# Time steps' bank emptied behind the first convolution, memory keys scaled two slots later, step polynomial on GpSimd

## The edit

The values' store no longer stands behind the keys' store; the keys' store moves behind the load of `z` slot 0. On DVE the scaling of the keys moves from behind convolution 0 to turn 2, behind the split of `xbcb` slot 3 and ahead of convolution 2; `icnt` and `pool_bs` move into the `q` stage. ACT's `exps` move from turn 2 to turn 1. DVE keeps of the polynomial only the sum `den` and its reciprocal; everything behind that, with the scaled max as two instructions in place of one, moves to POOL, and DVE waits for `a_t` before its first use of `dt_t`.

```diff
--- before.py
+++ after.py
@@ -448,10 +448,11 @@
                     if s.n0 + slot == 7:
                         sp.dma_start(X[:], xT_d).then_inc(s_in, 16)
                     if s.name == "xbcb" and slot == 3:
+                        all_taken(sp, st["xbca"].j0)
+                        sp.dma_start(mem_kv[1], V0[:]).then_inc(s_spill, 16)
+                    if s.name == "z" and slot == 0:
                         sp.wait_ge(q("kT.done"), nth("kT.done", 1))
                         sp.dma_start(mem_kv[0], kT[:]).then_inc(s_spill, 16)
-                        all_taken(sp, st["xbca"].j0)
-                        sp.dma_start(mem_kv[1], V0[:]).then_inc(s_spill, 16)
             for ft in range(KC):
                 sp.wait_ge(q("final"), ft + 1)
                 sp.dma_start(out_d[:, ft, :], T8[:, ft, :]).then_inc(s_out, 16)
@@ -1327,7 +1328,7 @@
                 splits_to(z.n0 + slot + AHEAD)
                 result(z, slot)
                 if slot == 0:
-                    act.wait_ge(s_spill, 32)
+                    act.wait_ge(s_spill, 16)
                 act_(Zs[:, :, slot * 256:(slot + 1) * 256], tiles2(G[(z.j0 + slot) % 2]), ACT.Silu)\
                     .then_inc(s_ev[(z.j0 + slot) % 2], 1)
 
@@ -1351,7 +1352,7 @@
                     f0 = 2 * xbc_slot(turn - 1)
                     conv_silu(f0, 2 * turn - 1)
                     conv_silu(f0 + 1, 2 * turn)
-                if turn == 2:
+                if turn == 1:
                     exps()
             conv_silu(6, 11)
             conv_silu(7, 12)
@@ -1363,7 +1364,7 @@
                 t, fh = divmod(b, 2)
                 act.wait_ge(q("ssm.xtr"), b + 1)
                 if b == 0:
-                    act.wait_ge(s_spill, 16)
+                    act.wait_ge(s_spill, 32)
                 act_(XsT[:, t, fh * 512:(fh + 1) * 512], T[b % 2][:, :], ACT.Copy).then_inc(q("ssm.xt"), 1)
                 if b == 1:
                     z_silu(1)
@@ -1951,15 +1952,6 @@
                     last.then_inc(q("ssm.cv"), 1)
 
             convolution(0)
-            dve.wait_ge(q("mem.rb"), nth("mem.rb", 1))
-            own(v.tensor_copy(R[:], O[0][:, 0:S]))
-            all_taken(dve, st["xv0"].j0)
-            v.tensor_tensor(kT[:], kT[:], bc(R[:].unsqueeze(1), [P, KC, S]), ALU.mult).then_inc(q("kT.done"), 1)
-            dve.wait_ge(q("consts"), 2)
-            own(v.reciprocal(icnt[:], icnt[:]))
-            own(v.tensor_tensor(pool_bs[:], par[:, COL["pool_b"]:COL["pool_b"] + 8],
-                                par[:, COL["pool_s"]:COL["pool_s"] + 8], ALU.mult))
-
             s = st["dtf"]
             splits_to(st["xbcb"].n0 + 1)
             dve.wait_ge(q("dtf.rb"), nth("dtf.rb", 1))
@@ -1971,37 +1963,24 @@
             v.tensor_scalar(tok["v"][:, :, 16:32], tok["v"][:, :, 16:32], -1.0, None, ALU.mult).then_inc(q("ssm.v"), 1)
             def steps_begun():
                 dve.wait_ge(q("ssm.exp"), 2)
-
                 own(v.tensor_scalar(tok["den"][:], tok["e"][:], 2.0, None, ALU.add))
-                own(v.reciprocal(tok["y"][:], tok["den"][:]))
-                own(v.tensor_tensor(tok["y"][:], tok["y"][:], tok["e"][:], ALU.mult))
-                own(v.tensor_tensor(tok["y2"][:], tok["y"][:], tok["y"][:], ALU.mult))
-                own(v.tensor_scalar(tok["poly"][:], tok["y2"][:], 2.0 / 17, 2.0 / 15, ALU.mult, ALU.add))
-                for k in (13, 11, 9):
-                    own(v.tensor_tensor(tok["poly"][:], tok["poly"][:], tok["y2"][:], ALU.mult))
-                    own(v.tensor_scalar(tok["poly"][:], tok["poly"][:], 2.0 / k, None, ALU.add))
-
-            def steps_and_gates():
-                for k in (7, 5, 3, 1):
-                    own(v.tensor_tensor(tok["poly"][:], tok["poly"][:], tok["y2"][:], ALU.mult))
-                    own(v.tensor_scalar(tok["poly"][:], tok["poly"][:], 2.0 / k, None, ALU.add))
-                own(v.tensor_tensor(tok["poly"][:], tok["poly"][:], tok["y"][:], ALU.mult))
-                own(v.scalar_tensor_tensor(tok["sp"][:], tok["v"][:], 0.0, tok["poly"][:], ALU.max, ALU.add))
-                own(v.tensor_copy(dt_t[:], tok["sp"][:, :, 0:16]))
-                own(v.tensor_scalar(negA[:], negA[:], -1.0, None, ALU.mult))
-                v.tensor_tensor(a_t[:], dt_t[:], bc(negA[:].unsqueeze(1), [P, 2, H]), ALU.mult).then_inc(q("ssm.a"), 1)
-
+                v.reciprocal(tok["y"][:], tok["den"][:]).then_inc(q("ssm.exp"), 1)
+
+            def memory_keys():
+                dve.wait_ge(q("mem.rb"), nth("mem.rb", 1))
+                own(v.tensor_copy(R[:], O[0][:, 0:S]))
+                all_taken(dve, st["xv0"].j0)
+                v.tensor_tensor(kT[:], kT[:], bc(R[:].unsqueeze(1), [P, KC, S]), ALU.mult).then_inc(q("kT.done"), 1)
 
             s = st["xbcb"]
             for turn in range(1, 6):
                 if turn < 5:
                     splits_to(s.n0 + turn - 1 + AHEAD)
+                if turn == 2:
+                    memory_keys()
                 convolution(turn)
                 if turn == 2:
                     steps_begun()
-                if turn == 3:
-                    splits_to(s.n0 + 3 + AHEAD)
-                    steps_and_gates()
 
 
             splits_to(s.n0 + s.slots - 1 + AHEAD)
@@ -2009,6 +1988,7 @@
             dve.wait_ge(q("ssm.cb"), 1)
             v.tensor_tensor(CB[:], O[0][:, :].rearrange("p (k c) -> p k c", k=4), bc(U[:].unsqueeze(1), [P, 4, P]),
                             ALU.mult).then_inc(q("ssm.cbm"), 1)
+            dve.wait_ge(q("ssm.a"), 1)
             for b in range(4):
                 t, fh = divmod(b, 2)
                 if b < 3:
@@ -2057,6 +2037,11 @@
                     splits_to(min(st[name].n0 + slot + AHEAD, st["wouta"].n0))
                     if mods[0] < 18:
                         modulation()
+                    if name == "q" and slot == 0:
+                        dve.wait_ge(q("consts"), 2)
+                        own(v.reciprocal(icnt[:], icnt[:]))
+                        own(v.tensor_tensor(pool_bs[:], par[:, COL["pool_b"]:COL["pool_b"] + 8],
+                                            par[:, COL["pool_s"]:COL["pool_s"] + 8], ALU.mult))
                     if name == "k" and slot == 0:
                         v.tensor_tensor(memN[:], memN[:], bc(R[:].unsqueeze(1), [P, KC, S]), ALU.mult)\
                             .then_inc(q("memN.done"), 1)
@@ -2425,6 +2410,22 @@
             g_.nop().then_inc(q("ssm.pad"), 1)
 
 
+            def steps_and_gates():
+                pool.wait_ge(q("ssm.exp"), 3)
+                own(g_.tensor_tensor(tok["y"][:], tok["y"][:], tok["e"][:], ALU.mult))
+                own(g_.tensor_tensor(tok["y2"][:], tok["y"][:], tok["y"][:], ALU.mult))
+                own(g_.tensor_scalar(tok["poly"][:], tok["y2"][:], 2.0 / 17, 2.0 / 15, ALU.mult, ALU.add))
+                for k in (13, 11, 9, 7, 5, 3, 1):
+                    own(g_.tensor_tensor(tok["poly"][:], tok["poly"][:], tok["y2"][:], ALU.mult))
+                    own(g_.tensor_scalar(tok["poly"][:], tok["poly"][:], 2.0 / k, None, ALU.add))
+                own(g_.tensor_tensor(tok["poly"][:], tok["poly"][:], tok["y"][:], ALU.mult))
+                own(g_.tensor_scalar(tok["mag"][:], tok["v"][:], 0.0, None, ALU.max))
+                own(g_.tensor_tensor(tok["sp"][:], tok["mag"][:], tok["poly"][:], ALU.add))
+                own(g_.tensor_copy(dt_t[:], tok["sp"][:, :, 0:16]))
+                own(g_.tensor_scalar(negA[:], negA[:], -1.0, None, ALU.mult))
+                g_.tensor_tensor(a_t[:], dt_t[:], bc(negA[:].unsqueeze(1), [P, 2, H]), ALU.mult).then_inc(q("ssm.a"), 1)
+
+            steps_and_gates()
             pool.wait_ge(q("ssm.a"), 1)
             pool.wait_ge(q("ssm.cv"), 12)
             for u in range(8):
```

## What the kernel has to compute

```python
h = layer_norm/modulation of x                      # 256 x 1024
z, xBC, dt, q, k, v, f = split(h @ w_in)            # one wide projection
xBC = silu(causal_depthwise_conv(xBC, width 4))     # 1536 channels: x (1024), B (256), C (256)
dt  = softplus(dt + dt_bias)                        # 16 heads: the time steps
A   = -exp(a_log);  a = dt * A                      # decay of each step and head
y   = ssd_chunked(x, dt, A, B, C)                   # state-space scan in two chunks of 128 tokens
y   = rms_norm(y * silu(z))                         # gate, then the output projection
# beside it: log-sigmoid of the 16 forget gates f (the same softplus, of -f), for the attention
# second block: k, v = split(rms_norm(mem) @ w_kv), needed much later by a cross attention
```

## Where the time went without the edit

| | before |
|---|---|
| median of three runs | 1562.21 us |
| profiled execution | 1563.86 us |
| its span, first to last instruction | 1561.7 us |
| PE busy | 1527.6 us (98%) |
| DVE busy | 1065.5 us (68%) |
| ACT busy | 838.8 us (54%) |
| POOL busy | 172.5 us (11%) |
| mean granted clock of TensorE | 0.995 |

### Profiler output for the unedited kernel

One profiled execution on the slowest core, in us unless ns is written; L12 is line 12 of the kernel. 1 busy time (PEld: TensorE's weight loads), 2 busy tenths in 40 slices (PEclk: granted clock), 3 DMA queues, 4 the chain that ended last, 5 costly groups with the idle time before them and its releaser, 6 DMA issues.

```text
span 1561.7 us, 31444 instructions
## 1 busy us (share of the span) xinstructions
PE 1527.6 (98%) x13010; PEld 1505.6 (96%) x13010; DVE 1065.5 (68%) x1518; ACT 838.8 (54%) x1229; POOL 172.5 (11%) x224
## 2 busy tenths in 40 slices
PE   7999999999999999999999999999998999999998
PEld 7999999999999999999999999999998899999997
DVE  6897878886556666575666556665667776576653
ACT  6665656755446444464544454444566655454443
POOL 2013200410113400010100000000000121000000
PEclk9999999999999999999999999999999999999999
DMA  9752973475554554562555565545655024255553
GB/s 379 291 192 93 369 294 136 142 259 195 193 189 161 195 190 163 188 233 100 186 199 190 168 217 190 188 165 193 224 193 187 29 74 171 108 189 190 185 179 119
DMA packets 45122, 293.12 MB, mean 188 GB/s; under 512 B 5200, under 2 KB 6496, under 8 KB 15712
## 3 DMA queue, kind: packets, MB, share of 16 engines
q1 hardware_dynamic: 41184, 265.49, 47.8%
q0 software_dynamic: 3840, 26.23, 4.3%
HBM read 288.02 MB, written 3.67 MB: 187 GB/s over the span
## 4 chain that ended last, share of the span: by engine, by line
PE 83%; DVE 8%; ACT 4%; DMA 3%; issue 1%; SPq 0%; DVEq 0%; ACTq 0%
PE G L467 24%; PE G L468 24%; PE G L469 24%; PE O L691 3%; DVE w_lo L1713 2%; ACT w_hi L1134 2%; PE T L679 1%; DMA mod_x<-w_ada 1%; PE L L946 1%; DMA raw<-w_xk 1%; DMA raw<-w_xbc 1%; PE L L830 1%; DVE mod_x L1680 1%; DVE XB L1947 1%; PE L L1094 1%
## 5 line engine op out<-in xcount | busy, mean ns | idle before, releaser
L1713 DVE TENSOR_TENSOR w_lo<-raw,w_hi 128x2048 fp32r<-128x2048 f32 (+2 forms) x253 | 534.9, 2117 | 208.2 <-ACT w_hi L1134 207.6
L467 PE MATMUL G<-x_hi,w_hi 128*128 128x256 f32 (+1 forms) x2161 | 602.5, 279 | 4.9 <-DVE tok_v L1968 2.4
L468 PE MATMUL G<-x_lo,w_hi 128*128 128x256 f32 (+1 forms) x2161 | 598.5, 277 | 0.0
L469 PE MATMUL G<-x_hi,w_lo 128*128 128x256 f32 (+1 forms) x2161 | 598.5, 277 | 0.0
L1134 ACT ACTIVATE w_hi<-raw 128x2048 fp32r<-128x2048 f32 (+1 forms) x258 | 455.3, 1768 | 133.2 <-DMA raw<-w_ffout 35.6
L467 PEld LDWEIGHTS G<-x_hi,w_hi 128*128 128x128 f32 (+1 forms) x2161 | 405.6, 188 | 8.2 <-DVE w_lo L1713 5.5
L468 PEld LDWEIGHTS G<-x_lo,w_hi 128*128 128x128 f32 (+1 forms) x2161 | 405.5, 188 | 0.1
L469 PEld LDWEIGHTS G<-x_hi,w_lo 128*128 128x128 f32 (+1 forms) x2161 | 405.6, 188 | 0.0
L467 PE MATMUL G<-hid_hi,w_hi 128*128 128x256 f32 x1271 | 355.7, 280 | 1.2 <-DVE hid_lo L1856 0.6
L468 PE MATMUL G<-hid_lo,w_hi 128*128 128x256 f32 x1271 | 351.4, 276 | 0.0
L469 PE MATMUL G<-hid_hi,w_lo 128*128 128x256 f32 x1271 | 351.4, 276 | 0.0
(11 more groups left out here) (452 smaller groups left out, 1929.9 us busy)
## 6 DMA issues: line engine op xcount, KB each, us to landing
raw<-w_f1in SPq DMA_DIRECT2D x44, 1024.0 KB, 4.8
raw<-w_f2in SPq DMA_DIRECT2D x44, 1024.0 KB, 4.8
raw<-w_f1out SPq DMA_DIRECT2D x32, 704.0 KB, 4.0
raw<-w_f2out SPq DMA_DIRECT2D x32, 704.0 KB, 4.1
raw<-w_ffin SPq DMA_DIRECT2D x16, 1024.0 KB, 4.9
raw<-w_ffout SPq DMA_DIRECT2D x16, 1024.0 KB, 4.8
mod_x<-w_ada POOLq DMA_DIRECT2D x12, 1024.0 KB, 7.9
mod_w<-w_ada POOLq DMA_DIRECT2D x8, 1024.0 KB, 12.8
```

What stands on the lines that cost most here:

```text
L467: mm(out, l_hi, r_hi, start=start, stop=False)
L468: mm(out, l_hi, r_lo, start=False, stop=False)
L469: return mm(out, l_lo, r_hi, start=False, stop=stop)
L1713: v.tensor_tensor(w_lo[b][:, 0:s.size], raw[b][:, 0:s.size], w_hi[b][:, 0:s.size].bitcast(F32), ALU.subtract).then_inc(s_lo, 1)
```

## Forecast, written ahead of the run

TensorE, busy 98% of the span, was taken as the bound. Later z slot 0 7.62, clock 1.7 and `q` stage 0.78 sum to +10.1 us: 1572.3 us, own range 1570 to 1575, 8-in-10 range 1563 to 1577.

## Timing with the edit

The kernel needs nearly the same time, 0.5% more.

The changed kernel takes 1570.68 us (median of 6, 1569.24 to 1572.48) against 1561.97 for the kernel before (median of 6, 1559.43 to 1566.69). The ratio is 1.005, interval 1.0038 to 1.0063, so it is slower by 5.9 to 9.8 us. The profiled execution took 1572.48 with a span of 1570.7, 9.0 more than before.

A forecast was written before the change was run, and what follows sets the result against it.

The forecast's parts named there:

- Time steps' bank: At `xbcb` slot 1, split and `tok_v` no longer follow the keys' scaling: PE's wait and lower clock, 4.0 us, go.
- Keys two slots later: R and kT behind slot 3's split delay the split of `xbcb` slot 4: a new PE wait of 1.6 us.
- Exponentials: On ScalarE ahead of slot 3's `w_hi`: slot 3's split is later, yet ends 1.4 us before PE wants it.
- Polynomial on GpSimd: Chain of 23 links before `a_t`, held by VectorE: PE stands 10.5 us, z slot 0 starts 7.62 us later.
- The clock behind that pause: Behind PE's 10.5 us pause for `a_t` the lower clock costs 1.7 us, bounds 0 and 3.4.
- `icnt` and `pool_bs`: In the `q` stage, ahead of a split PE already waits 1.10 us for: +0.78 us, ends 0 and 2.5.
- The stores: Keys' store ahead of loads of z slots 1 to 3, V0 store earlier, ScalarE's waits for both: priced at nothing.
- the first (GpSimd not held): GpSimd's chain is not held and ends at 101.8: total -1.0 us, 1561.2; chance 0.14.
- the second (eight links in a convolution): Quicker links: GpSimd's chain ends with the last convolution, before z slot 1's split: +5.9 us, 1568.1; chance 0.19.
- The third: VectorE and GpSimd each block the other for a whole instruction, convolution steps 0.83: +14.3 us, 1576.5; chance 0.07.

The follow-up runs named there:

- unheld chain: The changed kernel with VectorE waiting for `a_t` ahead of slot 4's split, so GpSimd's chain runs while VectorE stands still; 1573.29 us in one execution.

## Looking back

### Why the prediction was right, and where its sizes were off

The direction and the path were right, step by step.

- *Time steps' bank*: no wait at slot 1, clock 1.00 there. The kernel with that edit alone shows what it was worth.
- *Keys two slots later*: 1.6 forecast, 1.65 measured. That it leaves the clock alone was right too. *Exponentials*: the split of slot 3 lasts from 84.95 to 87.2, behind its `w_hi` and ahead of PE, as laid out.
- *Polynomial on GpSimd*: one link in each convolution step (18 in 18) was right; under a split no link gets past but the one that it holds, which ends with it. The mis-sized term is the step: it was taken as stretched to 0.60 and measured 0.49. Three convolutions were thus 1.9 us shorter than forecast. Moreover two splits each let out the link that they held, so that three links, not five, were left for the split of z slot 1 and behind it: 1.2 us. So `a_t` came 3.1 us earlier than forecast, +4.54 in place of +7.62, and PE waited 7.16 rather than about 10. The links beside convolutions took 0.32 to 0.51, not 0.5 to 0.6.
- *The clock behind that pause*: 2.96, in place of 1.7, inside the bounds of 0 and 3.4. Half the clock lasted 6.9 us, against 3.4 behind the 2.35 us pause, whose rate is thus no measure for this one. Nor does the pause alone set it: with the keys ahead of slot 3's split half the clock lasted 4.7 us behind 6.64 and the same part lost 2.09, with `icnt` moved 5.5 behind 7.36, and 2.33.
- *`icnt` and `pool_bs`*: 0.78 forecast, 0.80 measured as a wait. The 0.35 at 200.14 was not foreseen. The stores, priced at nothing, show no wait in PE's rows.

Sum: 10.1 forecast; less 3.1, plus 1.3 for the clock, plus 0.35, gives 8.65. Two errors of opposite sign made the total come closer than its parts.

Of the rivals, the first (GpSimd not held) and the second (eight links in a convolution) are refuted by GpSimd's rows. The third, where each side blocks the other for a whole instruction, is half right. GpSimd is held for the whole of a split. VectorE isn't: its steps beside a link took 0.49 and not 0.83, its splits 2.23 to 2.41, where a whole link on top of 2.29 would make 2.6. What the Trainium skill says (SBUF — State Buffer, Who interferes with whom), that the shared pair is locked and the second one blocks fully, thus agrees here for GpSimd behind a split (2.11 to 2.23 us for a link); for VectorE beside links of 64 columns the measurement decides: 0.01 a step.

The Trainium skill's 1.96 for a two-input operation on GpSimd (GPSIMD Engine Reference, 3.1 Elementwise) would make a 64-column link 0.43; undisturbed it took 0.32, 1.4 times the 0.23 of the same operation on VectorE (with the polynomial back there). The unheld chain took 9.26, nearer to the 9.9 of the forecast than to the 12 by that estimate.

### What to carry to other kernels

Work moved from VectorE to GpSimd is not priced by its own length but by the long VectorE instructions with two inputs in SBUF that it meets: each split held one link until its end, so here a chain of short dependent operations lost nearly 2 us per split that it crossed. Move such a chain only if whoever waits for it has other work to do first; here one reordering on PE, with the same chain, turned a loss of 8.7 us into none, and with two more edits into a gain of 3.9 to 7.7, 4 us better than with the polynomial on VectorE. And a wait that an edit takes away comes back at the next thing in that queue: follow the queue to the engine's next deadline before counting it won.

### What the runs showed of the hardware

- The hold between VectorE and GpSimd is one-sided with short GpSimd operations: up to 1.95 us for a link, 0.01 to 0.12 us for VectorE's instruction. Beside GpSimd's wide tiles (512 and 1024 columns) a split of 2.29 took between 2.29 (at 121.09 in the kernel before) and 3.88.
- It went with where the inputs lie. A split with one of its two inputs in PSUM held nothing: 0.32 against 2.23 for the link beside it.
- Pauses of PE of 1.63 to 1.90 us left the granted clock at 1.00. With the keys ahead of slot 3's split, one of 1.91 in the `q` stage was followed by 0.73 and 0.67; 2.35 in the earlier trace rows was followed by 0.54. Behind 2.35 us half the clock lasted some 3.4 us (0.54 over 3.7), behind 4.05 about 3.4 too, behind 7.16 some 6.9. The runs don't show why 1.90 and 1.91 differ. The two windows of that kernel behind the 1.91:

```profile
172.30:175.00 2.70, 2.68 (x17) 2.68 (x18) 2.70 (x5) 1.46 (x1) 0.15 (x1) 0.73 1.00 376
175.00:178.00 3.00, 3.00 (x20) 3.00 (x19) 2.72 (x2) 0.00 (x0) 0.38 (x1) 0.67 0.93 371
```
